# Routing on the unnormalised x, expert chunks loaded during the attention, and the context norm moved into the last expert round

**Profile.** How to read it: one execution, slowest core, us unless ns; L and a number is a source line. 1 busy time by engine, 2 the same in 40 slices (tenths; PEclk the granted TensorE clock), 3 DMA queues, 4 the chain that set the end, 5 groups by cost and what they waited for, 6 DMA issues and landing times.

```text
span 2026.3 us, 28951 instructions
## 1 busy us (share of the span) xinstructions
PE 1901.1 (94%) x11410; PEld 1507.2 (74%) x11410; DVE 1171.4 (58%) x2027; ACT 902.3 (45%) x1552; POOL 104.5 (5%) x156
## 2 busy tenths in 40 slices
PE   7989888898799999999998999999999899999999
PEld 7859854444677754588887888888777558998999
DVE  5657653232823356659885766666753456656665
ACT  5454322113553557742233532332274576445453
POOL 0000002221000000001000000001000000000000
PEclk9979899999899999999999999999999999999999
DMA  9616699999333100136553444555533012554553
GB/s 312 218 37 212 224 380 403 401 403 384 106 125 98 43 1 21 63 123 212 195 174 128 144 146 137 175 184 192 193 119 120 21 42 86 186 167 146 187 187 126
DMA packets 210822, 345.47 MB, mean 170 GB/s; under 512 B 13760, under 2 KB 158400, under 8 KB 209408
## 3 DMA queue, kind: packets, MB, share of 16 engines
q1 hardware_dynamic: 188592, 284.88, 40.5%
q0 software_dynamic: 21952, 57.97, 8.3%
q10 hardware_dynamic: 144, 0.79, 0.1%
HBM read 392.86 MB, written 1.05 MB: 194 GB/s over the span
## 4 chain that ended last, share of the span: by engine, by line
PE 77%; DVE 9%; DMA 6%; ACT 5%; issue 2%; SPq 0%; DVEq 0%; ACTq 0%
PE PS L842 19%; PE PS L844 19%; PE PS L843 19%; PE PS L949 3%; PE PS L1159 2%; PE PS L965 2%; DMA A<-in_w_exp 2%; DVE CR L1795 2%; PE PS L977 2%; ACT CR L1380 2%; PE PS L1142 1%; PE PS L955 1%; PE PS L1187 1%; DMA ring<-in_w_exp 1%; DMA HXW<-in_w_exp 1%
## 5 line engine op out<-in xcount | busy, mean ns | idle before, releaser
L1795 DVE TENSOR_TENSOR CR<-ring,CR 128x1024 fp32r<-128x1024 f32 x328 | 400.3, 1222 | 338.0 <-ACT CR L1380 328.2
L842 PE MATMUL PS<-HX,CR 128*128 128x256 f32 (+1 forms) x1496 | 506.2, 338 | 30.0 <-DVE HX L1844 14.6
L843 PE MATMUL PS<-HX,CR 128*128 128x256 f32 (+1 forms) x1496 | 495.9, 331 | 0.0
L844 PE MATMUL PS<-HX,CR 128*128 128x256 f32 (+1 forms) x1496 | 495.5, 331 | 0.0
L1380 ACT ACTIVATE CR<-ring 128x1024 fp32r<-128x1024 f32 x328 | 344.2, 1051 | 268.7 <-PE PS L844 267.1
L842 PEld LDWEIGHTS PS<-HX,CR 128*128 128x128 f32 x1496 | 289.5, 194 | 66.5 <-issue 40.1
L842 PE MATMUL PS<-AR,CR 128*128 128x256 f32 (+1 forms) x960 | 317.8, 331 | 8.5 <-DVE AR L1907 8.5
L843 PE MATMUL PS<-AR,CR 128*128 128x256 f32 (+1 forms) x960 | 316.9, 330 | 0.0
L844 PE MATMUL PS<-AR,CR 128*128 128x256 f32 (+1 forms) x960 | 316.9, 330 | 0.0
L843 PEld LDWEIGHTS PS<-HX,CR 128*128 128x128 f32 x1496 | 289.4, 193 | 29.3 <-issue 4.6
L844 PEld LDWEIGHTS PS<-HX,CR 128*128 128x128 f32 x1496 | 289.1, 193 | 25.3
(11 more groups left out here) (264 smaller groups left out, 2436.7 us busy)
## 6 DMA issues: line engine op xcount, KB each, us to landing
ring<-in_w_in SPq DMA_DIRECT2D x66, 1024.0 KB, 5.3
ring<-in_ffn_w SPq DMA_DIRECT2D x64, 1024.0 KB, 5.3
LC<-in_w_mod POOLq DMA_DIRECT2D x48, 512.0 KB, 4.0
BR<-in_w_mod POOLq DMA_DIRECT2D x48, 512.0 KB, 3.7
A<-in_w_exp SPq DMA_DIRECT2D x14, 1536.0 KB, 18.8
SCR<-in_w_exp SPq DMA_DIRECT2D x12, 1536.0 KB, 16.7
ring<-in_w_out SPq DMA_DIRECT2D x12, 1024.0 KB, 4.8
ring<-in_w_exp SPq DMA_DIRECT2D x8, 1536.0 KB, 18.1
```

The lines of the kernel that those rows point to most:

```text
L842: pe.matmul(bank, wh, xh, start=start, stop=False)
L843: pe.matmul(bank, wh, xl, start=False, stop=False)
L844: return pe.matmul(bank, wl, xh, start=False, stop=stop)
L1795: dve.tensor_tensor(lo, src, hi, ALU.subtract).then_inc(lo_done, 1)
```

**Timings so far.**

- time, median of 3 runs: 2027.55 us (2023.39 to 2028.67)
- time of the profiled execution: 2028.5 us
- its span: 2026.3 us
- mean granted TensorE clock: 0.972
- busy: TensorE, VectorE, ScalarE: 94%, 58%, 45%
- shares of the chain that ended last: TensorE, VectorE, DMA, ScalarE: 77%, 9%, 6%, 5%
- DMA rate, 100 to 200 us, 200 to 300 us: 119, 297 GB/s
- DMA rate, each 50 us from 300 to 500 us: 403, 402, 402, 395 GB/s
- first products of expert round 0 begin: 277.60 us
- last expert products end: about 501 us

**Task.**

```
x = x + merged @ w_out                                   # end of the attention of block 1
h = rms_norm(x, ffn_norm_g)
g = softmax(h @ w_rg + b_rg); group = argmax(g)          # top-1 of 4 groups
e = softmax((h @ w_re + b_re)[group]); top 2 of 8        # 32 experts
x = x + sum over the chosen experts of weight * SwiGLU(h)
ple = rms_norm(p @ w_ple, ple_norm_g)
x = x + sigmoid(rms_norm(x, ple_gate_norm_g) @ w_ple_gate) * ple
# block 2, layer 0
h  = modulate(rms_norm(x,   g_norm1), sh1, sc1)          # 256 tokens
hc = modulate(rms_norm(ctx, g_norm1), mc[0], mc[1])      # 256 context rows, which nothing changed so far
p, pc = h @ w_in, hc @ w_in[:, :N]                       # k, q, ... projections
```

**Change tried.** The router's products take x times the gain (f32, straight from VectorE into the upper half of `NS2`) as each output tile arrives, and the root of the token's mean square is applied to the finished logits; the sums of squares are taken per token, so that the root is a column of two values. The gathered rows get the same root when the turned tiles are evacuated. The bias comes with the masks. Expert chunks 1 and 5 are issued before the attention of block 1, 4 between the output projection's weights when the last gate tile is done, 0 when the merged values are done, 6 and 7 behind the last output tile; for this the buffers of the chunk pairs are exchanged, and three of the early modulation steps go from the output projection into the merge. The embedding's scaling and the whole context half of the norm for layer 0 are made in the last expert round. The context halves of `k0` and `k1` are multiplied beside the norm of x, and the x halves follow. One more weight chunk is split ahead of the embedding gate's norm.

```diff
+ALOFT = (1, 5)
...
+    plan.tile("logits", "dve")
     plan.tile("n_ffn", "act")
-    plan.block("w_router", t["w_r"], KD, 36)
-    plan.tile("router", "act")
-    plan.chunk("w_router", 0, KD, 0, 36, ("tile", len(plan.tiles)), len(plan.tiles))
-    plan.tile("logits", "dve")
...
+HX_A = HX[:, 0, :, :].rearrange("p k n -> p (k n)").rearrange("p (a k n) -> p a k n", a=2, k=KD)
...
-    return (A[:, 10240:16384], ring[:, :, :].rearrange("p a n -> p (a n)"), SCR[:, :], HXW[:, 0:6 * CHUNK]
+    return (A[:, 10240:16384], ring[:, :, :].rearrange("p a n -> p (a n)"), HXW[:, 2 * CHUNK:8 * CHUNK], SCR[:, :]
...
-    return (LC[:, :], HXW[:, 6 * CHUNK:8 * CHUNK], BR[:, 0:2 * CHUNK])[m % OW]
+    return (LC[:, :], HXW[:, 0:2 * CHUNK], BR[:, 0:2 * CHUNK])[m % OW]
...
+    for n in range(RING, plan.n_before_moe):
+        if n == plan.block_at["w_Agate000"] + RING:
+            for m in ALOFT:
+                load_expert_part(m)
+        load_block(n)
+        if n == plan.block_at["w_Aout2"]:
+            sp.wait_ge(tile_ready, plan.tile_at["Agate113"] + 1)
+            load_expert_part(4)
+            load_fourth(1)
+        if n == plan.block_at["w_Aout4"]:
+            sp.wait_ge(mod_used, MOD_EARLY)
+            sp.dma_start(WR, t["w_r"].rearrange("(k p) n -> p k n", p=P)).then_inc(router_loaded, 16)
+            sp.wait_ge(merged, KD)
+            load_expert_part(0)
             load_fourth(0)
-        if n == NW - 1:
-            load_fourth(1)
-            sp.wait_ge(ple_ready, 4)
-            load_fourth(2)
+        if n == 2 * RING:
+            sp.dma_start(X[:, :, S:2 * S], t["ctxT"].rearrange("(k p) n -> p k n", p=P)).then_inc(loaded_ctx, 16)
+
+    for n in (2, 3):
+        for m in range(n - 2, n):
+            wait_used([x for x in range(plan.n_before_moe) if x % RING == m][-1])
+        load_expert_part(n)
+    sp.wait_ge(tile_ready, plan.tile_at["Aout7"] + 1)
+    for n in (6, 7):
+        load_expert_part(n)
+    sp.wait_ge(ple_ready, 4)
+    load_fourth(2)
+    for n in range(NW, EXPERT_CHUNKS):
+        wait_expert_used(sp, n - NW)
+        load_expert_part(n)
...
+    opened = []
+
+    def context_half(tile):
+
+        bank, W = open_tile(tile), split_weights()
+        opened.append((bank, W))
+        pe.wait_ge(ctx_split, KD)
+        for k in range(KD):
+            product(bank[:, S:2 * S], [part[:, k, :] for part in W], (HH[:, k, S:2 * S], HL[:, k, S:2 * S]), k,
+                    k == 0, k == KD - 1, True)
+
+    def other_half(tiles):
+
+        for k in range(KD):
+            pe.wait_ge(normed, waits.pop(0))
+            for bank, w in opened:
+                mm = product(bank[:, 0:S], [part[:, k, :] for part in w], (HH[:, k, 0:S], HL[:, k, 0:S]), k,
+                             False, k == KD - 1, True)
                 if k == KD - 1:
                     mm.then_inc(tile_ready, 1)
...
+    def route_products():
+
+        pe.wait_ge(router_loaded, 16)
+        logits, sums = open_tile("logits"), open_tile("n_ffn")
+
+        def logit(k):
+            pe.wait_ge(gained, k + 1)
+            for j in range(ST):
+                mm = pe.matmul(logits[:, 36 * j:36 * j + 36], NS2[:, k, S + j * P:S + j * P + P], WR[:, k, :],
+                               start=(k == 0 and j == 0), stop=(k == KD - 1), skip_group_check=True)
+            return mm
+
+        def token_sums(k):
+            for j in range(ST):
+                mm = pe.matmul(sums[:, j:j + 1], NS2[:, k, j * P:j * P + P], ONES[:, 0:1],
+                               start=(k == 0 and j == 0), stop=(k > 0), skip_group_check=True)
+            return mm
+        for k in range(KD - 1):
+            logit(k)
+        c["summed"] += 1
+        pe.wait_ge(summed, c["summed"])
+        token_sums(0)
+        logit(KD - 1).then_inc(tile_ready, 1)
+        c["squares"] += KD
+        pe.wait_ge(squares, c["squares"])
+        token_sums(KD - 1).then_inc(tile_ready, 1)
...
-    norm_tail("n_ffn", ns(S, NS2), S)
-    h_ready(1)
+    route_products()
...
+    def turn_tokens(i):
+
+        j, half = i // 2, i % 2
+        for d in range(4 * half, 4 * half + 4):
+            mm = pe.transpose(PS[:, 4 + i, (d % 4) * P:(d % 4) * P + P], NS2[:, d, S + j * P:S + j * P + P],
+                              IDENT)
+        mm.then_inc(h_turned, 1)
+    for i in range(2 * ST):
+        turn_tokens(i)
     pe.wait_ge(ple_loaded, 32)
     embed(0)
     embed(1)
...
     token_rows(1)
+    embed(2)
+    embed(3)
...
     gather(0, 0)
+    gather(0, 1)
     token_rows(0)
-    gather(0, 1)
...
         T = b["T"]
-        norm_tail(f"{L}n1", ns(512 if l else S), 512 if l else S)
-        if l == 0:
-            c["normed"] += KD
-        h_ready(2 if l else 1)
+        if l:
+            norm_tail(f"{L}n1", ns(512), 512)
+            h_ready(2)
+        else:
+            halves = [f"{L}k{j}" for j in range(FIRST)]
+            context_half(halves[0])
+            norm_tail(f"{L}n1", ns(S), S)
+            context_half(halves[1])
+            h_ready(1)
...
-        fm3_first([f"{L}k{j}" for j in range(FIRST)], 512)
+        if l:
+            fm3_first([f"{L}k{j}" for j in range(FIRST)], 512)
+        else:
+            other_half(halves)
...
-    norm("n_ffn", KD, lambda k: X[:, k, 0:S], lambda k: NS2[:, k, 0:S], S, 1.0 / D, lambda k: f"Aout{k}")
+    ln_exp()
+    for k in range(KD):
+        norm_square(k, lambda k: X[:, k, 0:S], lambda k: NS2[:, k, 0:S], lambda k: f"Aout{k}")
+    inverse_root("n_ffn", ROOTS, 1.0 / D, ST).then_inc(rstd, 1)
...
         act.wait_ge(h_turned, i + 1)
-        act.activation(HT[:, i // 2, (i % 2) * 512:(i % 2) * 512 + 512], PS[:, 4 + i, :], ACT.Copy
-                       ).then_inc(h_copied, 1)
-
+        act.activation(HT[:, i // 2, (i % 2) * 512:(i % 2) * 512 + 512], PS[:, 4 + i, :],
...
+    act.wait_ge(rstd, 4)
     turned(0)
     turned(1)
     act.wait_ge(router_group, 1)
     act.activation(RX["gexp"], RX["gsub"], ACT.Exp).then_inc(router_exp, 1)
     turned(2)
     turned(3)
+    copy_ple(0)
...
+    def context_high(k0):
+        for k in range(k0, k0 + KD // 2):
+            act.wait_ge(ctx_scaled, k + 1)
+            act.activation(HH[:, k, S:2 * S], NSC[:, k, :], ACT.Identity, bias=MOD[:, 0, k, 1:2]
+                           ).then_inc(ctx_high, 1)
...
         wait_expert_used(act, EXP_CHUNKS * b + 3)
         act.activation(HID[:, b % 2, :], GU[:, 0:S], ACT.Silu).then_inc(silu_done, 1)
+        if nxt == ROUNDS:
+            context_high(0)
         act.wait_ge(hid_turned, b + 1)
         act.activation(HIDT[:, b % 2, :], GU[:, 0:S], ACT.Copy).then_inc(hid_copied, 1)
+        if nxt == ROUNDS:
+            context_high(KD // 2)
...
     split("n_pleg", first + 2)
+    split("pleg0")
...
         evacuate(name, SG[:, j % 4, 0:S], ACT.Sigmoid, T=S)
-        if j >= 2:
-            norm_square(j - 2, lambda k: X[:, k, 0:S], lambda k: NS[:, k, 0:S], lambda k: f"pleg{k}")
-        act.wait_ge(ctx_scaled, j + 1)
-        act.activation(HH[:, j, S:2 * S], NS[:, j, S:2 * S], ACT.Identity, bias=MOD[:, 0, j, 1:2]
-                       ).then_inc(ctx_high, 1)
+        if j:
+            norm_square(j - 1, lambda k: X[:, k, 0:S], lambda k: NS[:, k, 0:S], lambda k: f"pleg{k}")
...
-                    if L == "A" and (j % 2 or b and not hf):
+                    if L == "A" and (j % 2 or b != hf or b and j == 0):
                         modulate_next(0)
...
+        ps = bank("logits")
+        wait_rstd()
+        for i in range(ST):
+            ins = dve.scalar_tensor_tensor(out=lg[:, i, :], in0=ps[:, 36 * i:36 * i + 36], scalar=ROOTS[:, i:i + 1],
+                                           in1=ROUTER_BIAS, op0=ALU.mult, op1=ALU.add)
+        ins.then_inc(freed["dve"], 1)
         own("logits")
...
-        if j < 3:
-            modulate_next(0)
+        dve.tensor_scalar(NS2[:, j, S:2 * S], X[:, j, 0:S], vec("ffn_g", j), None, ALU.mult
+                          ).then_inc(gained, 1)
     assert c["mod"][0] == 2 * MOD_EARLY
-    split("n_ffn")
-    norm_split(S, lambda st, k: vec("ffn_g", k), where=NS2)
...
+    def embedding_scale():
+        for k in range(KD):
+            dve.scalar_tensor_tensor(out=PL[:, k, :], in0=PLT[k // 2][:, k % 2 * S:k % 2 * S + S],
+                                     scalar=vec("ple_g", k), in1=R[:, 1, 0:S], op0=ALU.mult, op1=ALU.mult
+                                     ).then_inc(ple_scaled, 1)
+
+    def context_rest(k0, k1):
+        dve.wait_ge(ctx_scaled, KD)
+        for k in range(k0, k1):
+            dve.wait_ge(ctx_high, k + 1)
+            dve.scalar_tensor_tensor(out=HL[:, k, S:2 * S], in0=NSC[:, k, :], scalar=MOD[:, 0, k, 1:2],
+                                     in1=HH[:, k, S:2 * S], op0=ALU.add, op1=ALU.subtract).then_inc(ctx_split, 1)
...
     for b in range(ROUNDS):
+        if b == ROUNDS - 1:
+            dve.wait_ge(ple_root, 2)
+            for k in range(KD):
```

(126 more changed lines are left out.)

15 lines of the change are left out of this document (3 added, 12 removed).

**Predicted.** The prediction took small norm and routing operations, expert weights at about 400 GB/s and VectorE in the embedding gate as the bounds; 7 + 7 + 6 = 20 us saved gave 2007 us, range 1999 to 2016.

**Outcome.** The kernel now needs 0.69% less time.

The changed kernel takes 2013.82 us (median of 6 runs, 2011.65 to 2014.93), the kernel before in the same runs 2028.09: a ratio of 0.9931, with a 95% interval of 0.9921 to 0.9942. That is 14.3 us less.

The account below looks back on a forecast made before the run.

Parts of the forecast that it names:

- the routing: Between block 1's attention and round 0: routing starts near 252.3 us, 7 us earlier, and round 0's products follow by as much.
- the embedding gate: Embedding gate loop: without context work and scaling, the next norm's sums come about 8 us sooner, less 1 us: 7 us.
- the first projections: First projections of block 2: half the work moves into the norm's idle time at the higher clock, saving 6 us.
- the 1 us: End of the last expert round: the context work moved there was to cost 1 us.
- its strongest way to the other side: Output projection's weights queue behind 5 MB of expert chunks, arrive late, TensorE's clock falls: 2036 us; chance of slower 0.03.
- the earlier loads keep the stream from holding the rounds back: Expert rounds: earlier loads move some 8 MB ahead of the expert stream, so that it does not delay the rounds.
- it is only shifted: Expert rounds: the weight stream stays as long as before and only moves earlier, by 7 us.

**Why the prediction was right, and where a term was not.**

**The main cause.** The 14.3 us come from behind the expert rounds. With the embedding's scaling and the context's norm put back behind the rounds and into the embedding gate's loop, the kernel took 2021.68 us instead of 2013.82; with the first two projections of block 2 whole again, 2018.76; with both undone, 2028.24, and the kernel before took 2027.92. In the loop VectorE had set a pace of 3.31 us a tile; with its context work gone TensorE runs through, and the sums of the next norm start 37.9 us after the last expert product instead of 44.8.

The forecast added up three terms, 7 us for the routing, 7 for the embedding gate and 6 for the first projections, to 20 us. The last two are worth 14.4 us by the measured times, 13 in the forecast; the first brought nothing. That 2013.82 us still lies in the stated range, 1999 to 2016, is due to a range that is wide enough to lose one whole term.

**Right: the embedding gate, 7 us.** The forecast took VectorE's pace of 3.31 us a tile against TensorE's 2.9, and the scaling ahead of the loop, as about 8 us, less 1 for the context work at the end of the last round. The traces show 6.9 us (44.8 less 37.9), the run with the work put back 7.9, and the last tiles of the loop come 2.88 us apart. That the number fits so well is in part luck. Eight times 0.41 us and the 3.2 us of scaling in the trace before (514.60 to 517.81) make 6.5 us and not 8; and the 1 us was not there: the gate's first product starts 10.5 us after the last expert product, with the context work in the last round and without it (9.9 us in the kernel before). The mark is not clean either: the first context half now stands ahead of the sums on TensorE, which start 1.9 us after the last write of x (534.86) and 1.0 us after it (532.73) where the products were whole. About 0.9 us of the next term thus belong to this one.

**Right: the first projections, 6 us.** The forecast moved half of 48 products into the norm's idle time, at the higher clock. From the sums' start to the evacuation of the first projection (ScalarE's copy of its finished sums) it is 9.7 us instead of 17.4, 7.8 us less; whole again, the products cost 4.9 us. Where the halves were not there, TensorE was busy for 2.99 and 2.19 of 5 us around the norm, and its granted clock was 0.50 and 0.55 from 535 to 545 us; with them it stayed at 1.00. The Trainium skill, TensorE: Matmul & The Clock Gate, Part 1, says that the throttled state is the default and that activity releases it; these two traces agree.

**Mis-sized: the routing, 7 us.** The step that failed is that the routing starts 7 us earlier and round 0 with it. Round 0 started 1.8 us earlier in the trace, and the routing with its loads alone took 2028.24 us against 2027.92, no gain that can be measured. The mechanism was there: from the last residual (the last output tile added to x) to the routing's first operation it is 5.0 us (253.57 to 258.56) instead of 10.3 (249.20 to 259.53), and from the last residual to round 0 22.3 instead of 28.4. But the last residual itself came 4.4 us later, because the last block of the output projection's weights stood behind the wait for the early modulation, an expert chunk and a fourth lane on the same queue: it was issued 6.3 us later than before and landed 16.8 us after its issue instead of 8.0. With only that block issued first, ahead of that wait and those loads, the kernel took 2008.91 us, 4.9 us less. The prediction had named weights that queue behind expert chunks as its strongest way to the other side, at 2036 us, and had left it out of the sum. The Trainium skill, DMA: Bandwidth & Descriptors, Queues, rings and completion order, says that each DMA engine consumes descriptors in ring order; the 16.8 us behind those loads and the 6.8 us ahead of them agree.

A smaller part of the same term: the root was taken to start as early behind the last residual as before. The router's 32 products and the token sums stand in one row on TensorE, 4.4 us (253.53 to 257.90), and the root starts 4.4 us behind the start of the last residual instead of 1.7.

**Wrong: the earlier loads keep the stream from holding the rounds back.** Most of them were not needed. Without the early issue of chunks 1, 4 and 5 and of one fourth lane, and with that block first, the kernel took 2007.29 us, as fast as with them (2008.91). The stream does set the pace of the rounds: from 278 to 500 us the changed kernel's queues moved 88.0 MB at 396 GB/s, and landings of expert chunks are 53% of the chain of waits in that stretch. But, as the forecast also said, it is only shifted: each load waits for a slot that a round has used, so it starts as much earlier as round 0 does, and the 12 rounds take 222 to 223 us from first to last product in each of these traces.

**What to carry to other kernels.**

A prefetch that is issued ahead of the running stage's own weights on the same queue can hold that stage up, by its bytes and by the wait in front of it (4.9 us here for both): place it behind the last block that is still needed, even where the queue looks idle on average. Look for which engine sets a loop's pace, and move that engine's work, and the products that need no new data, into the waits around it; a loop in which TensorE then never idles also kept its clock here (1.00 from 515 to 545 us). A latency taken out of a chain counts only if what stands ahead of it in the chain does not move.

**What the runs showed that was not expected.**

The start of the output projection moved between profiles of kernels that share nearly all their code up to there: the first block of the output projection's weights was issued at 197.1 to 200.7 us in six profiles of the changed kernel and its variants, and at 199.35 in the kernel before. The stretch from there to round 0 took 75 to 79 us in the four traces that have the routing and the loads as the change places them, and 78 before. So the 1.8 us at round 0 in one trace were no gain by themselves, and neither were the 5.1 us in the trace of the routing and the loads alone: 12 runs of that part showed a ratio of 1.0005. A lead at one mark in one trace is to be checked by the measured times of several runs. And the expert rounds took 222 to 223 us whether round 0 began at 269.9 or 277.8 us, with the queues near 400 GB/s in each: an earlier start was passed on in full to the end of the rounds.
